# GpSimd makes every second low part of the weight tiles from the first tile of each mixer stage on

**Profile.** The page is one execution under the profiler, slowest core; times in us unless marked ns, Lnnn a source line. Parts: engine busy times, 40 slices in busy tenths (PEclk is TensorE's granted clock), DMA queues, the critical chain, the costliest instruction groups (busy, mean ns, idle before and its releaser), DMA issues.

```text
span 2295.3 us, 35248 instructions
## 1 busy us (share of the span) xinstructions
PE 2267.0 (99%) x14374; PEld 1997.5 (87%) x14374; DVE 1506.7 (66%) x2315; ACT 1201.8 (52%) x1780; POOL 286.1 (12%) x247
## 2 busy tenths in 40 slices
PE   9999999999999999999999999999999999999999
PEld 8988999889889978777898887888998887888997
DVE  6655557866566568666666687756765687657754
ACT  5445654554444455444545555565554556555643
POOL 1100100000000000000001122434010123333000
PEclk9999999999999999999999999999999999999999
DMA  8866645566666666445667564445676654445664
GB/s 238 222 205 193 168 128 169 166 193 193 196 198 186 199 202 184 156 138 166 191 194 220 187 194 148 121 146 179 195 217 199 192 163 135 138 138 176 193 200 148
DMA packets 275570, 411.72 MB, mean 179 GB/s; under 512 B 13770, under 2 KB 153946, under 8 KB 275408
## 3 DMA queue, kind: packets, MB, share of 16 engines
q1 hardware_dynamic: 268544, 389.59, 55.8%
q0 software_dynamic: 6432, 19.28, 3.2%
q10 hardware_dynamic: 432, 0.59, 0.1%
HBM read 408.31 MB, written 1.10 MB: 178 GB/s over the span
## 4 chain that ended last, share of the span: by engine, by line
PE 90%; DVE 7%; ACT 1%; POOL 1%; issue 0%; DMA 0%; SPq 0%; ACTq 0%; DVEq 0%
PE banks L1952 15%; PE banks L1954 15%; PE banks L1953 15%; PE banks L1991 10%; PE banks L1992 10%; PE banks L2000 10%; DVE w_lo L2567 3%; PE banks L2104 2%; PE banks L2045 1%; PE banks L2089 1%; PE banks L2068 1%; PE banks L2200 1%; PE banks L1935 1%; PE banks L2057 1%; PE banks L1941 1%; PE banks L1936 1%
## 5 line engine op out<-in xcount | busy, mean ns | idle before, releaser
L2567 DVE TENSOR_TENSOR w_lo<-w_raw,w_hi 128x1024 fp32r<-128x1024 f32 x688 | 840.4, 1227 | 483.7 <-ACT w_hi L2233 481.3
L2233 ACT ACTIVATE w_hi<-w_raw 128x1024 fp32r<-128x1024 f32 (+2 forms) x744 | 778.4, 1050 | 508.2 <-PE banks L1954 342.1
L1991 PE MATMUL banks<-xt,w_hi 128*128 128x256 f32 x2112 | 497.3, 278 | 4.6 <-DVE w_lo L2567 3.1
L1992 PE MATMUL banks<-xt,w_lo 128*128 128x256 f32 x2112 | 493.5, 277 | 0.0
L1991 PEld LDWEIGHTS banks<-xt,w_hi 128*128 128x128 f32 x2112 | 397.2, 188 | 7.2 <-DVE w_lo L2567 4.2
L1992 PEld LDWEIGHTS banks<-xt,w_lo 128*128 128x128 f32 x2112 | 397.2, 188 | 0.0
L1952 PE MATMUL banks<-w_hi,xt_stationary 128*128 128x512 f32 (+2 forms) x720 | 291.6, 405 | 5.0 <-DVE w_lo L2567 4.1
L2000 PE MATMUL banks<-xt,w_hi 128*128 128x256 f32 x2112 | 283.4, 277 | 0.0
L1954 PE MATMUL banks<-w_hi,xt_stationary 128*128 128x512 f32 (+2 forms) x720 | 277.1, 385 | 0.0
L1953 PE MATMUL banks<-w_lo,xt_stationary 128*128 128x512 f32 (+2 forms) x720 | 275.9, 383 | 0.0
L2000 PEld LDWEIGHTS banks<-xt,w_hi 128*128 128x128 f32 x2112 | 260.0, 188 | 0.0
(11 more groups left out here) (452 smaller groups left out, 3270.2 us busy)
## 6 DMA issues: line engine op xcount, KB each, us to landing
w_raw<-in_w_mlp SPq DMA_DIRECT2D x128, 512.0 KB, 4.3
w_raw<-in_w_in SPq DMA_DIRECT2D x104, 512.0 KB, 3.7
w_raw<-in_ffn_w_gate SPq DMA_DIRECT2D x88, 512.0 KB, 4.5
w_raw<-in_ffn_w_up SPq DMA_DIRECT2D x88, 512.0 KB, 4.5
w_raw<-in_ffn_w_down SPq DMA_DIRECT2D x88, 512.0 KB, 4.3
w_raw<-in_attn_w_in SPq DMA_DIRECT2D x72, 512.0 KB, 3.8
w_raw<-in_ret_w_in SPq DMA_DIRECT2D x64, 512.0 KB, 4.1
w_raw<-in_ret_w_out SPq DMA_DIRECT2D x16, 512.0 KB, 3.9
```

The source lines that it names most:

```text
L1991: pe.matmul(out[f], hi[:, cols], xh, start=(c == 0), stop=False)
L1992: pe.matmul(out[f], lo[:, cols], xh, start=False, stop=False)
L2233: act.activation(k.w_hi[i % SPLIT][:, 0:m], k.raw[i % RAW][:, 0:m], ACT.Copy).then_inc(*ev.mark(k.w_hi_made, ("w_hi", i)))
L2567: dve.tensor_tensor(lo, raw, hi.bitcast(F32), ALU.subtract).then_inc(*ev.mark(k.w_lo_made, ("w_lo", i)))
```

**Timings so far.**

| | before |
|---|---|
| median of the runs | 2300.59 us |
| the profiled execution's own time | 2296.59 us |
| its span in the trace | 2295.3 us |
| TensorE busy | 2267.0 us (99%) |
| VectorE busy | 1506.7 us (66%) |
| ScalarE busy | 1201.8 us (52%) |
| GpSimd busy | 286.1 us (12%) |
| `w_lo` of 128x1024 on VectorE, line 2567 | 688 of them, mean 1227 ns |
| `w_lo` of 128x1024 on GpSimd, line 3329 | 56 of them, mean 2417 ns; starts between 1406.7 and 2114.8 us |
| `w_lo` of all shapes on VectorE that start between 1304.3 and 1397.2 us | 34 |

**Task.**

```python
def second_block(x, mem, positions, g_mix, w_in, b_gate, ...):
    for l in range(DEPTH):                       # DEPTH = 2
        h = rmsnorm(x, g_mix[l])
        dq, dk, dv, c_q, c_kv_kr, xq, gate_logits = jnp.split(h @ w_in[l], split_idx, axis=-1)
        y_diff = diff_attention(dq, dk, dv, ...) @ w_diff_o[l]
        y_mla = latent_attention(c_q, c_kv_kr, ...) @ w_mla_o[l]
        mem_n = rmsnorm(mem, mem_gain[l])
        y_mem = memory_cross_attention(xq, mem_n, w_mem_kv[l], ...) @ w_cross_o[l]
        gates = jax.nn.sigmoid((gate_logits + b_gate[l]).reshape(B, S, N_BRANCHES, D))
        merged = gates[:, :, 0] * y_diff + gates[:, :, 1] * y_mla + gates[:, :, 2] * y_mem
        x = x + merged @ w_out[l]
        u = rmsnorm(x, g_mlp[l]) @ w_mlp1[l]
        x = x + jnp.square(jax.nn.relu(u)) @ w_mlp2[l]
```

**Patch.**

`share` becomes 2 at the start of every mix stage instead of at its first attention heads. Even tiles of the projections of the memory and of the tokens then have their low part made by GpSimd. The other stages, and the mix stages from their heads on, are as they were.

```diff
@@ order()
             self.act_share = 3 if kind in ("mix", "dilated") else 2
-            self.share = 0
+            self.share = 2 if kind == "mix" else 0
             self.following = self.stages[n + 1] if n + 1 < len(self.stages) else None
@@ mix(), outputs()
             yield from need("qt", "kt", "v")
-            self.share = 2
             yield from attend("diff", 2, diff_done)
```

**Effect.** The edit cost 1.1% of the run time.

| | before | after |
|---|---|---|
| median of the runs | 2300.77 us (4 runs) | 2325.04 us (4 runs) |
| ratio, with 95% interval | | 1.011 (1.0098 to 1.0123) |
| span of the profiled execution | 2295.3 us | 2323.1 us |
| TensorE's mean granted clock in it | 0.999 | 0.994 |
| VectorE busy | 1506.7 us | 1494.8 us |

The kernel became 24 us slower, 1.1%. Forty low parts moved, twenty in each mixer.

The account below looks back on a forecast made before the run. TensorE was taken to bound the kernel where the change acts. At most 3.6 us of its idle time won, less 1.5 us of costs, gave about 2 us gained: 2298.5 us, range 2292 to 2307 us.

Parts of the forecast that it names:

- What bounds the stretch, and what there was to win: Mix-stage projections: TensorE bounds them; only its idle time, 2 x 1.8 us, 3.6 us at most, can be won.
- The relief of VectorE: Mix-stage projections: 17 low parts leave VectorE, some 21 us per stage, most staying free despite 1.31 us low parts.
- The costs of 1 to 2 us on the path: Mix-stage projections: VectorE slower beside GpSimd, and powers queued behind a 2.4 us subtraction, cost 1 to 2 us.
- room: Mix-stage projections: GpSimd, busy for only 22.5 of 100 us, can take 41 us of low parts.
- The strongest way to the other side: Mix stages: even tiles queue behind GpSimd's powers or gains; TensorE waits some 3 us more at two places each; 2312 us.
- no change: Whole kernel: time within 0.2% of the kernel before, chance 0.57; slower by over 0.2% had 0.23.

Follow-up runs that it names:

- the three fills: Changed kernel, but GpSimd writes zeros three times over each of the 40 moved low parts instead of subtracting; 2318.39 us, ratio 1.0078.

**Why the prediction was wrong.**

The prediction was 2298.5 us with 2292 to 2307 as its range; the kernel took 2325.04 us (ratio to the kernel before 1.011, interval 1.0098 to 1.0123).

**The main cause.** The prediction's sum was a gain of 3.6 us less a cost of 1 to 2 us, and the cost is the term that failed: it was 28 us, 2325.0 us with the moved low parts subtracted by GpSimd against 2296.9 us with the same low parts made by nobody. It has two halves. First, GpSimd's subtraction of two SBUF tiles stops the VectorE instructions that also read two operands from SBUF until it is over. VectorE then makes its remaining low parts late, and TensorE waits for them: 12.2 us instead of 4.1. With zeros written for the same 2.45 us in place of the subtraction, and all waits kept, the kernel took 2311.4 us, so this hold-up is worth 13.6 us. Second, GpSimd's work is long and queued in a chain that TensorE waits for: 2311.4 - 2296.9, 14.5 us. By the intervals of the ratios each half is known to some 5 us, so which of them is the larger is not shown. Less the 3.6 us of relief they give the 24 us.

**What bounds the stretch, and what there was to win.** That TensorE bounds it, and that only its idle time of 1.8 us in each mixer, 3.6 us in all, can be won, held. With the moved low parts made by no engine the kernel took 2296.9 us, against 2300.5 us for the kernel before, measured beside it: 3.6 us.

**The relief of VectorE (failed).** The prediction gave VectorE some 21 us in each mixer, "most of" which would stay free, since beside GpSimd its own low parts took 1.31 us in place of 1.22 in the heads. VectorE's busy time fell by 43.0 us for the 40 low parts when nobody made them, and by 11.9 us in the change: 31 us, or 0.78 us for each low part on GpSimd, came back as standing still. So about 6 us in each mixer stayed free, not most of 21. The mean over the heads was the wrong row to size it by: in the kernel before, 45% of VectorE's busy time there (1410 to 1590 us) is in instructions that read the PSUM banks, and 17% in the projections (1304 to 1400 us). From 1350 to 1400 us VectorE is 86% busy, with runs of twelve rotation instructions that read two SBUF tiles, and one of them met by a subtraction takes 2.89 us in place of 0.69; its low parts took 1.51 us from 1325 to 1410 us in the change, not 1.31. Though the balance of busy time stayed positive, the delay fell on the low part that stands behind the rotations, and that one ended last: 5.4 us of waiting in each mixer.

**The costs of 1 to 2 us on the path (failed).** GpSimd was said to have room, being busy for 22.5 us of 100. Room by busy time is not time to spare in a chain. A tile's high part can only be made when the tile four earlier is used, and then a low part takes 2.4 us where it took 1.2, behind powers of up to 3.3 us and a pair of gains of 4.0 us together. Without any hold-up, but with GpSimd's length, the kernel was 14.5 us slower than with nobody making the low parts, and 1.0 us more or less of GpSimd at each tile moved it by 13 us (2305.2 and 2318.4 us). The strongest way to the other side that the prediction named, waits for GpSimd's ordered queue at a time of 2312 us, describes this half, and was held less likely than no change. That 2312 us is so near the 2311.4 us without a hold-up is luck: it stood for four waits of some 3 us, and there were six waits for GpSimd of 1.0 to 2.2 us and two for VectorE of 1.6 us. It left out the other half.

**The two halves are not a sum of waits.** With TensorE freed from waiting for GpSimd while GpSimd still subtracted, the kernel took 2321.4 us: only 3.7 us came back, though 9.6 us of waits were named after GpSimd. TensorE then waited for the late VectorE instead. The low parts alternate between two makers, and both were late.

**What the prediction did not have: the clock.** Behind each wait of 5.4 us TensorE's granted clock fell to its lower level, 1.2 GHz, for about 4 us, and 0.86 was the mean of that 25 us stretch in the first mixer. This adds an estimated 2 us in each mixer: nine or ten multiplications every 0.43 us in place of 0.23. In the kernel before, no wait there is longer than 1.5 us and the clock stays at 1.00. The split into 13.6 and 14.5 us holds these costs too; with the zeros written for 2.45 us the mean clock fell once in the first mixer, to 0.93 from 1300 to 1325 us behind a wait of 2.2 us.

**The mechanism.** The standing still was seen at the 128x512 addition of the keys' rotation: 2.89 us in place of 0.69, over 0.55 us behind GpSimd's subtraction, while no VectorE instruction of two SBUF operands was longer beside zero-fills. GpSimd's subtraction is longer too where VectorE is already at such an instruction when it begins: 2.55 us at 1396.44 us in the change, 2.40 us at most other places. The Trainium skill, "SBUF — State Buffer", sections "SBUF: two separate sides" and "Who interferes with whom", says that a VectorE instruction with two SBUF inputs and a GpSimd instruction that reads SBUF exclude each other through a shared port pair for the whole instruction, and that GpSimd instructions that only write do not. The traces agree on both points for the wide tiles, by these numbers. By that rule a low part of 2.4 us on GpSimd blocks VectorE for up to 2.4 us, to save it one of 1.2 us; the longest delay in these rows is 2.2 us. The powers behave otherwise, and there the measurement decides: in the kernel before, two powers of 128x16 keep GpSimd busy from 1356.02 us for 5.99 us and read SBUF too, and VectorE's rotations beside them take 0.68 to 0.71 us.

**What stays open.** The moved low parts were zeros in the runs with zero-fills, and the high part stood for them in the run with nobody making them; that the values change no time was not tested. How much of the 14.5 us is the time of the low part itself, and how much is the delay of the powers behind it (at the norms of the keys VectorE waited 4.9 us for them from 1325 to 1410 us with the zero-fills of 2.45 us, 1.9 us in the kernel before), was not separated. Of the 24.3 us, 17.7 us are waits for low parts and about 5 us, an estimate, the lower clock (behind both waits of 5.4 us, and once behind one of 1.8 us); the rest is not itemised.

**What to carry to other kernels.**

Before work goes from VectorE to GpSimd, look at what both read: if the GpSimd instruction reads wide SBUF tiles, price it at up to its own duration on both engines wherever VectorE works with two SBUF operands (here 31 us of VectorE came back for 40 subtractions), and take that stretch's own instructions, not a mean from another stage. Compare the new duration with the slack of the chain that TensorE waits for, not with GpSimd's idle share. A wait of the engine that bounds the kernel names the last maker only; where makers alternate, freeing one of them may show the other.

**What the runs showed of the hardware that was not expected.**

- Writing 128x1024 float32 zeros on GpSimd takes 0.95 us and holds up no VectorE instruction of two SBUF operands; subtracting two such tiles takes 2.39 us and stops them completely, not in part: the held 128x512 one ends 0.55 us after GpSimd, nearly its own 0.69 us.
- VectorE's reductions of a single SBUF operand keep their 0.68 us beside all of this. One small form of a single SBUF operand does not: the 128x8 `TENSOR_SCALAR` on `norm_sums` took 1.18 us in place of 0.17 at 1386.69 us, to the end of the subtraction begun at 1385.43 us, and beside the zero-fills of 2.45 us its mean from 1325 to 1410 us was 0.34 us where it was 0.17 in the kernel before. One of these took 0.40 us at 1387.13 us, to the end of the last fill at 1387.50 us. So both the subtraction and the fill held this form; why was not tested.
- GpSimd's powers on 128x16, some 3 us each, do not hold up VectorE, although they read SBUF. The small operands are the visible difference; no run tested it.
- Behind each wait of 5.4 us TensorE ran at 1.2 GHz for some 4 us. Shorter waits went both ways: behind 1.8 us at about 1887 us its multiplications were 0.43 us apart until 1890.65 us, while behind 2.1, 1.5 and 1.8 us in the first mixer the clock of the stretches stayed at 1.00. With the three fills the clock fell behind waits of 2.7, 2.0 and 2.1 us in the first mixer and of 2.0 and 2.1 us in the second. In the change and in the kernel before TensorE waits 2.2 us at about 1070 us, in the same program, and the mean clock from 1070 to 1075 us was 0.68 in the one execution and 1.00 in the other. What told these apart was not tested.
